# Modulation chunks in a streamed two-layer step: from an eight-matmul fp32r chunk between the products to four fp32 column strips behind them

## The chip, the core and the metric

One program on one core of a Trainium2 chip. The metric is device time in microseconds (us), the median of the runs listed below. The engines are TensorE (PE in the rows; its weight loads are PEld), VectorE (DVE), ScalarE (ACT), GpSimd (POOL) and SyncE (SP, which here issues the weight loads from device memory).

## The reference

Two layers work on 256 tokens (128 context, 128 latent) of width 2048. Ahead of everything a layer needs its modulation vectors; the rest is attention or a Mamba-2 mixer, and an MLP, each scaled, shifted and gated by them:

```python
def ada_mod(cond, w, b):
    m = jax.nn.silu(cond) @ w + b              # w: 2048 x 12288 per layer
    return jnp.split(m[:, None, :], 6, axis=-1)

for i in range(DEPTH):                         # 2 layers
    mp = ada_mod(c_ctx[None, :], mod_w[i], mod_b[i])   # one vector for context tokens
    ms = ada_mod(c, mod_w[i], mod_b[i])                # one vector for latent tokens
    hp = modulate(rms_norm(xp, norm_mix[i]), mp[0], mp[1])
    ...
    xp = xp + mp[2] * op
    ...
    xp = xp + mp[5] * (jnp.square(jax.nn.relu(hp @ mlp_w1[i])) @ mlp_w2[i])
```

All arrays are fp32. The modulation is a product of only two vectors with 2 x 2048 x 12288 weights; the other products have 256 tokens.

## The kernel before

Weights are streamed in chunks of 4 x 128 rows by 512 columns, 1024 KB each, through `raw`, four slots used in turn: chunk T goes to slot T % 4, and SP issues its load when chunk T - 4 has been used up (`lo_ready`, L329 to L332). There are two kinds of chunk. An L chunk belongs to a layer product. An M chunk belongs to the modulation product. Four of a kind (q = 0 to 3) make one output block of 512 columns, a group; in the phases of pattern "LM" a group has four M and four L chunks.

Each chunk, of either kind, is split for fp32r, which keeps fewer bits: ACT writes `w_hi` (two instructions, L436), DVE writes `w_lo` = raw - w_hi (two instructions, L692). Both have two slots, freed by TensorE (`w_read`). For an L chunk TensorE multiplies, per 128-row tile and 128-column block, `w_hi` with 512 columns (the high and low parts of the tokens) and `w_lo` with 256. For an M chunk the stationary operand is a 128-column slice of `cond_w`, of which 4 columns are of use, and `w_hi` and `w_lo` are the moving operands, 512 columns each: eight matmuls (L1089) that all add into `MROW`.

After the four chunks of both kinds ACT copies `MROW` to `m_rows` (L473), four tiny matmuls (L1136, "combining") turn it into columns, and DVE adds the bias (L762). The L result in banks 0 to 3 goes out by ACT (L485, the second 256 columns to `U`), DVE (L782, adds the first 256, which frees the bank through `bank_free`) and a step of its own kind (`finish`). ACT and DVE take their work in program order, and each splits the first chunk of the next group ahead of these copies and adds; the next group's first product waits for `bank_free`.

The order of chunks is fixed by a table:

```python
PAT = {"M": ..., "L": ...,
       "LM": [(t, q) for q in range(4) for t in ("M", "L")]}   # M0 L0 M1 L1 M2 L2 M3 L3
```

The stages: 8 groups of M alone (phase 0); then 12 LM groups (q, k, v), attention, 4 LM groups (wo), and for the first MLP four times 4 LM groups (up) and 4 L groups (down); then 8 LM groups (z), 12 L groups (xbc), the scans, and L groups to the end. So there are 40 LM groups.

Of the kernel before, what the change touches and what calls it, by code (L numbers as in the profile page):

```python
# [56 lines left out]
    "LM": [(t, q) for q in range(4) for t in ("M", "L")],  # L57
# [54 lines left out]
def program(nc, ins, outs):  # L112
# [3 lines left out]
    owner = [p for p in ph for _ in range(p.m * p.n)]  # L116

# [5 lines left out]

    def read_count(T, u):

        p = owner[T]
        return 4 * T + 4 if by_block(p, (T - p.T0) % p.m) else 4 * T + 2 * (u + 1)

    ctx = ExitStack()
    with ctx:  # L130
# [37 lines left out]
        cond_w = sb("cond_w", [P, KT * 4 + P - 4], F32R)  # L168
        cond = cond_w[:, 0:KT * 4].rearrange("p (t v) -> p t v", v=4)
        modA = sb("modA", [P, KT, 2])  # L170
        rbc = sb("rbc", [P, TOK])
        m_rows = sb("m_rows", [4, CH_N])
# [6 lines left out]
        comb = sb("comb", [4, 2])  # L179
# [44 lines left out]
        w_read = sem("w_read")  # L224
        evac = sem("evac")
# [51 lines left out]
        def first_splits(p):  # L277


            if p.pat == "LM":  # L280
                return {0: ((), (2,)), 1: ((), (3, 4)), 2: ((), (5, 6)), 3: ((), (7,))}
            return {0: ((), ()), 1: ((), ()), 2: ((2,), ()), 3: ((3,), ())}

        after_norm = {1, 5, 13, 16, 18}


        @block.sync
        def _(sp):
# [19 lines left out]
            def scan_loads():  # L308
                sp.wait_ge(ac_w, 16)
                sp.wait_ge(w_read, 4 * by_name["wout0"].T0)  # L310
                sp.wait_ge(group_out, G_END["xbc"])
                for g in range(SSM_GROUPS):
                    load_units(g, 0)
                    load_units(g, 1)
                    load_ea(g)

            for p in ph:
                def body(rep, shift, p=p):

                    free, col0 = [], rep * p.width  # L320
                    if not isinstance(shift, int):
                        free = [sp.snap(2 * (p.T0 + rep * p.m + c - RAW_SLOTS + 1) + shift * (2 * p.m))
                                for c in range(p.m)]
                        col0 = sp.snap(rep * p.width + shift * p.width)
# [14 lines left out]
        def _(pool):  # L339
# [3 lines left out]
            pool.dma_start(comb[:, :], c[0:4, 5, 0:2]).then_inc(cin, 16)  # L343
# [32 lines left out]
            pool.wait_ge(w_read, 4 * (by_name["wo"].T0))  # L376
# [14 lines left out]
            pool.wait_ge(w_read, 4 * by_name["wout0"].T0)  # L391
# [25 lines left out]
        def _(act):  # L417
# [8 lines left out]
            def split(T, rate, shift):  # L426

                p = owner[T]
                typ, _q = p.chunks[(T - p.T0) % p.m]
                n = HALF if typ == "M" else CH_KT // 2 * p.width  # L430
                for u in range(2):
                    if u == 0:
                        act.wait_ge(raw_in[T % RAW_SLOTS], 16 * (T // RAW_SLOTS + 1) + shift * (4 * rate))
                    if T >= 2:
                        act.wait_ge(w_read, read_count(T - 2, u) + shift * (4 * rate))
                    nc.scalar.activation(w_hi[:, T % 2, u * n:(u + 1) * n], raw[:, T % RAW_SLOTS, u * n:(u + 1) * n],  # L436
                                         ACT.Copy).then_inc(hi_ready, 1)
# [7 lines left out]
            def phase(k, norm_next=False):  # L445
# [10 lines left out]
                def body(rep, shift):  # L456
                    last = rep == p.n - 1
                    for c in range(1, p.m):
                        if rep or k not in after_norm:
# [3 lines left out]
                    nxt = p.T0 + (rep + 1) * p.m  # L463
                    if nxt < N_CHUNKS:

                        split(nxt, p.m, shift)
                    if "M" in p.pat:
                        mg = p.M0 + rep
                        last_m = p.T0 + rep * p.m + max(c for c in range(p.m) if p.chunks[c][0] == "M")
                        act.wait_ge(w_read, 4 * (last_m + 1) + shift * (4 * p.m))  # L470
                        if mg:
                            act.wait_ge(m_cols, mg + shift)
                        nc.scalar.activation(m_rows[:, :], MROW[0:4, :], ACT.Copy).then_inc(m_rows_in, 1)  # L473
# [3 lines left out]
                    if "L" in p.pat:  # L477
                        gi = p.G0 + rep
                        for b in range(p.width // P):

                            done = 4 * (p.T0 + rep * p.m + p.m - 1) + (b + 1 if p.width == CH_N else 4)
                            act.wait_ge(w_read, done + shift * (4 * p.m))
# [3 lines left out]
                            i.then_inc(evac, 1 if p.width == CH_N else 4)  # L486
                    if last and p.kind in ("z", "xbc"):
# [12 lines left out]
            def norm(g_done, p):  # L500
# [7 lines left out]
                for t in range(4):  # L508
# [3 lines left out]
                    for c in first_splits(p)[t][0] + first_splits(p)[t][1]:  # L512
# [4 lines left out]
            nc.scalar.activation(csil[:, :, :], PAR[:, 0, 96:128].rearrange("p (v t) -> p v t", v=2),  # L517
                                 ACT.Silu).then_inc(cond_in, 1)
            act.wait_ge(cond_in, 1)
            nc.scalar.activation(cond[:, :, 0:2], csil[:, :, :].rearrange("p v t -> p t v"),  # L520
                                 ACT.Copy).then_inc(cond_in, 1)
            split(0, 4, 0)
# [153 lines left out]
        def _(dve):  # L676
# [8 lines left out]
            def split(T, rate, shift):  # L685
                p = owner[T]
                typ, _q = p.chunks[(T - p.T0) % p.m]
                n = HALF if typ == "M" else CH_KT // 2 * p.width
                for u in range(2):
                    dve.wait_ge(hi_ready, 2 * T + u + 1 + shift * (2 * rate))  # L690
                    s = slice(u * n, (u + 1) * n)
                    nc.vector.tensor_tensor(w_lo[:, T % 2, s], raw[:, T % RAW_SLOTS, s], w_hi[:, T % 2, s],  # L692
                                            ALU.subtract).then_inc(lo_ready, 1)

            E2_STEPS = {"w1": 2, "xbc": 2}

            def phase(k):
# [68 lines left out]
                def body(rep, shift):  # L766
                    early = 3 if p.pat == "LM" else 2
                    for c in range(1, p.m):
                        if c == early and rep and "L" in p.pat:
                            finish(rep - 1, shift)  # L770
                        if c == early and rep and "M" in p.pat:
                            mod_bias(rep - 1, shift)
                        if rep or k not in after_norm:
                            split(p.T0 + rep * p.m + c, p.m, shift)
                    nxt = p.T0 + (rep + 1) * p.m
                    if nxt < N_CHUNKS:
# [7 lines left out]
                    if rep == p.n - 1:  # L784
                        if "L" in p.pat:
                            finish(rep, 0)
                        if "M" in p.pat:
                            mod_bias(rep, 0)
# [4 lines left out]
            def norm(layer, scale, shift_, gain, p=None, last=False):  # L793

                k = norms[0]
                norms[0] += 1
                if not last:
# [14 lines left out]
                for t in range(4):  # L812
# [20 lines left out]
                    for c in after:  # L833
# [8 lines left out]
            nc.vector.memset(cond_w[:, KT * 4:].bitcast(F32), 0.0)  # L842
# [5 lines left out]
            dve.wait_ge(cond_in, 2)  # L848
            nc.vector.tensor_tensor(cond[:, :, 2:4], csil[:, :, :].rearrange("p v t -> p t v"), cond[:, :, 0:2],
                                    ALU.subtract).then_inc(cond_in, 1)  # L850
            split(0, 4, 0)
# [215 lines left out]
        def _(pe):  # L1067
            def phase(k, ready):
# [5 lines left out]
                def body(s):  # L1074
                    for c, (typ, q) in enumerate(p.chunks):
                        T = p.T0 + c
                        slot = T % 2
                        if typ == "M":
                            for u in range(2):
                                pe.wait_ge(lo_ready, 2 * T + u + 1 + s * (2 * p.m))  # L1080
                                for kk in range(2):
                                    kt = 2 * u + kk

                                    at = 4 * (4 * q + kt)
                                    lhs = cond_w[:, at:at + P]
                                    for part, w in enumerate((w_hi, w_lo)):
                                        first = q == 0 and kt == 0 and part == 0
                                        last = q == 3 and kt == 3 and part == 1
                                        i = nc.tensor.matmul(MROW[:, :], lhs, w[:, slot, kt * CH_N:(kt + 1) * CH_N],  # L1089
                                                             start=first, stop=last)  # L1090
                                i.then_inc(w_read, 2)
# [23 lines left out]
                        if block_order:  # L1115
                            for b in range(nb):
                                bank_wait(b)
                                if b == 0:
                                    pe.wait_ge(lo_ready, 2 * T + 1 + s * (2 * p.m))
                                    products(b, (0, 1))  # L1120
                                    pe.wait_ge(lo_ready, 2 * T + 2 + s * (2 * p.m))
                                products(b, (2, 3) if b == 0 else range(4)).then_inc(w_read, 4 // nb)
                        else:
                            for u in range(2):
                                pe.wait_ge(lo_ready, 2 * T + u + 1 + s * (2 * p.m))
# [4 lines left out]
                                i.then_inc(w_read, 2)  # L1130
                    if "M" in p.pat:
# [13 lines left out]
            def norm():  # L1145

                for k in range(KT):
# [24 lines left out]
            pe.wait_ge(cond_in, 3)  # L1172
# [208 lines left out]
def constants():  # L1381
# [13 lines left out]
    c[[0, 1, 2, 3], 5, [0, 1, 0, 1]] = 1.0  # L1395
# [19 lines left out]
```

## Time and profile before

| | us |
|---|---|
| median of 3 runs | 3327.42 |
| lowest, highest | 3326.25, 3329.38 |
| the profiled execution: its own time | 3329.38 |
| the profiled execution: span, first to last instruction | 3327.3 |
| TensorE busy in the span | 3118.2 |
| VectorE busy | 2217.1 |
| ScalarE busy | 1682.3 |

The span is 2.1 us shorter than that execution's own time. A matmul's duration in the rows is its whole passage through a pipelined array; what one costs in a stream is the distance between two starts. A plain fp32 matmul leaves two MATMUL records, an fp32r one leaves one.

### The profile page before, as it was taken

How to read it: one execution, taken by the hardware profiler on the slowest of the kernel's cores; microseconds unless marked ns; L12 is line 12 of the kernel's file. 1: busy time of each engine (PE TensorE's matmuls, PEld its weight loads, DVE VectorE, ACT ScalarE, POOL GpSimd, SP SyncE). 2: the span in 40 equal slices, each digit the busy share in tenths (PEclk: the TensorE clock that was granted, in tenths of full speed). 3: DMA queues.
4: the chain of work that ended last, by engine and by line, in shares of the span. 5: the costliest groups of instructions: out<-in, count | busy, mean ns of one | idle time of the engine just before them, and what ended most of it. 6: DMA issues, size and time to landing. Idle time of an engine off the chain costs nothing.

```text
span 3327.3 us, 42457 instructions
## 1 busy us (share of the span) xinstructions
PE 3118.2 (94%) x17357; PEld 2667.0 (80%) x17357; DVE 2217.1 (67%) x2980; ACT 1682.3 (51%) x2217; POOL 44.2 (1%) x71
## 2 busy tenths in 40 slices
PE   6899998989999999999799999966799999999998
PEld 4688887878888888888588888855687888888887
DVE  6866666677667676676666576678766665666565
ACT  5655555555455454454466544476444444444443
POOL 1000000000000000000000000011000000000000
PEclk9999999999999999999799999977899999999999
DMA  9777773757577586684477655566254556555652
GB/s 320 270 263 268 277 265 142 277 202 264 194 250 244 189 276 214 217 273 155 153 267 272 235 184 184 177 189 179 89 178 151 177 180 188 190 184 184 190 188 89
DMA packets 378577, 697.77 MB, mean 210 GB/s; under 512 B 12192, under 2 KB 55392, under 8 KB 377360
## 3 DMA queue, kind: packets, MB, share of 16 engines
q1 hardware_dynamic: 373568, 676.38, 60.3%
q0 software_dynamic: 4816, 18.69, 1.6%
q8 instruction: 137, 2.24, 0.3%
q14 instruction: 56, 0.46, 0.0%
HBM read 686.50 MB, written 8.52 MB: 209 GB/s over the span
## 4 chain that ended last, share of the span: by engine, by line
PE 43%; DVE 5%; DMA 1%; ACT 1%; issue 1%; SPq 1%; POOL 0%; DVEq 0%; ACTq 0%; POOLq 0%
PE bank L1106 26%; PE bank L1105 13%; PE bank L1089 2%; DMA bc_prompt<-ac_scratch 1%; PE bank L1108 1%; SPq L306 1%; PE bank L1351 0%; DVE w_lo L692 0%; DVE bc_prompt L987 0%; DVE xd L953 0%; DVE bc_prompt L943 0%; DVE ROOM L1046 0%; DVE ROOM L1044 0%; DVE ea L1016 0%; DVE SQ L823 0%
## 5 line engine op out<-in xcount | busy, mean ns | idle before, releaser
L692 DVE TENSOR_TENSOR w_lo<-raw,w_hi 128x1024 fp32r<-128x1024 f32 x1256 | 1482.0, 1217 | 713.5 <-ACT w_hi L436 713.4
L436 ACT ACTIVATE w_hi<-raw 128x1024 fp32r<-128x1024 f32 x1256 | 1270.1, 1051 | 1047.5 <-PE bank L1106 1018.3
L1106 PE MATMUL bank<-HL,w_hi 128*128 128x512 f32 x4368 | 1549.6, 401 | 60.1 <-DVE HL L810 28.2
L1105 PE MATMUL bank<-HL,w_lo 128*128 128x256 f32 x4095 | 1162.9, 284 | 24.1 <-DVE HL L810 15.0
L1106 PEld LDWEIGHTS bank<-HL,w_hi 128*128 128x128 f32 x4368 | 814.8, 190 | 240.8 <-DVE HL L810 29.9
L1106 PE MATMUL bank<-HID,w_hi 128*128 128x512 f32 x2560 | 894.2, 398 | 0.3 <-issue 0.3
L1105 PEld LDWEIGHTS bank<-HL,w_lo 128*128 128x128 f32 x4095 | 781.7, 191 | 56.9 <-DVE HL L810 17.1
L1105 PE MATMUL bank<-HID,w_lo 128*128 128x256 f32 x2400 | 675.0, 281 | 0.0
L1106 PEld LDWEIGHTS bank<-HID,w_hi 128*128 128x128 f32 x2560 | 471.1, 188 | 104.5 <-issue 0.7
L1105 PEld LDWEIGHTS bank<-HID,w_lo 128*128 128x128 f32 x2400 | 453.6, 189 | 8.0 <-DVE w_lo L692 0.7
L782 DVE TENSOR_TENSOR U<-bank,U 128x256 f32<-128x256 f32 x433 | 181.6, 422 | 264.8 <-ACT U L485 264.8
L485 ACT ACTIVATE U<-bank 128x256 f32<-128x256 f32 x433 | 165.2, 384 | 347.0 <-PE bank L1106 343.4
L1089 PE MATMUL bank<-w_hi,cond_w 128*128 128x512 f32 x768 | 313.2, 408 | 10.5 <-DVE w_lo L692 9.9
L1089 PE MATMUL bank<-w_lo,cond_w 128*128 128x512 f32 x768 | 305.3, 398 | 0.0
L1089 PEld LDWEIGHTS bank<-w_hi,cond_w 128*128 128x128 f32 x768 | 146.0, 190 | 48.0 <-DVE w_lo L692 20.1
L1089 PEld LDWEIGHTS bank<-w_lo,cond_w 128*128 128x128 f32 x768 | 146.0, 190 | 31.2
L733 DVE SCALAR_TENSOR_TENSOR X<-U,modv,X 128x128 f32<-128x128 f32 x352 | 96.1, 346 | 0.4
L1108 PE MATMUL bank<-HL,w_lo 128*128 128x256 f32 x273 | 78.3, 287 | 0.0
L1108 PEld LDWEIGHTS bank<-HL,w_lo 128*128 128x128 f32 x273 | 54.2, 199 | 11.1
L1136 PEld LDWEIGHTS bank<-comb,m_rows 4*128 4x128 f32 x384 | 46.2, 186 | 18.8 <-issue 9.9
L510 ACT ACTIVATE HL<-SQ 128x1024 fp32r<-128x1024 f32 x16 | 16.9, 1058 | 82.4 <-DVE SQ L828 82.4
L1136 PE MATMUL bank<-comb,m_rows 4*128 4x2 f32 x384 | 50.3, 249 | 5.4 <-ACT m_rows L473 5.4
(202 smaller groups left out, 1343.2 us busy)
## 6 DMA issues: line engine op xcount, KB each, us to landing
raw<-in_mlp_w SPq DMA_DIRECT2D x256, 1024.0 KB, 5.4
raw<-in_mod_w SPq DMA_DIRECT2D x192, 1024.0 KB, 6.4
raw<-in_ssm_w_in SPq DMA_DIRECT2D x80, 1024.0 KB, 5.0
raw<-in_na_wqkv SPq DMA_DIRECT2D x48, 1024.0 KB, 5.1
raw<-in_ssm_w_out SPq DMA_DIRECT2D x32, 1024.0 KB, 5.0
raw<-in_na_wo SPq DMA_DIRECT2D x16, 1024.0 KB, 5.1
bc_prompt<-ac_scratch SPq DMA_DIRECT2D x16, 512.0 KB, 6.0
bc_sample<-ac_scratch SPq DMA_DIRECT2D x16, 512.0 KB, 5.9
```

What stands on the lines that cost most here:

```text
L306: sp.dma_start(ea[64 * h:64 * h + 64, d, :, :], src).then_inc(ea_in, 16)
L436: nc.scalar.activation(w_hi[:, T % 2, u * n:(u + 1) * n], raw[:, T % RAW_SLOTS, u * n:(u + 1) * n], ACT.Copy).then_inc(hi_ready, 1)
L485: i = nc.scalar.activation(U[:, b, :], bank[b][:, TOK:2 * TOK], ACT.Copy)
L510: nc.scalar.activation(HL[:, 4 * t:4 * t + 4, 0:TOK], SQ[:, 4 * t:4 * t + 4, :], ACT.Copy).then_inc(oper_hi, 1)
L692: nc.vector.tensor_tensor(w_lo[:, T % 2, s], raw[:, T % RAW_SLOTS, s], w_hi[:, T % 2, s], ALU.subtract).then_inc(lo_ready, 1)
L733: i = nc.vector.scalar_tensor_tensor(xt, U[:, b, r * SEQ:(r + 1) * SEQ], gt, xt, ALU.mult, ALU.add)
L782: i = nc.vector.tensor_tensor(U[:, b, :], bank[b][:, 0:TOK], U[:, b, :], ALU.add)
L1089: i = nc.tensor.matmul(MROW[:, :], lhs, w[:, slot, kt * CH_N:(kt + 1) * CH_N], start=first, stop=last)
L1105: nc.tensor.matmul(bank[b][:, 0:TOK], lo, a[:, 0:TOK], start=False, stop=False)
L1106: i = nc.tensor.matmul(bank[b][:, :], hi, a, start=first, stop=last)
L1108: i = nc.tensor.matmul(bank[b][:, 0:TOK], lo, a[:, 0:TOK], start=False, stop=False)
L1136: i = nc.tensor.matmul(MCOL[:, 2 * b:2 * b + 2], m_rows[:, b * P:(b + 1) * P], comb[:, :], start=True, stop=True)
```

## The change

An M chunk is no longer split. TensorE reads it as fp32 out of `raw`: per chunk four matmuls, one for each 128-row tile, each with 32 columns of `cond_w` as the stationary operand and its own 32 partitions of `MROW` as the output. A new semaphore `m_read` tells that an M chunk was read; the load that goes to its slot waits for it. In the LM pattern the four M chunks come behind the four L chunks. The combining of a group is put off until after the first chunk of the next group (or to the next norm), and its bias add too. `m_rows` has 128 rows now, and `comb` sums the strips. Splits and their counters concern L chunks alone.

```diff
-    "LM": [(t, q) for q in range(4) for t in ("M", "L")],
+    "LM": [(t, q) for t in ("L", "M") for q in range(4)],
...
+        def split_ahead(k, rep):
+
+            p = ph[k]
+            if rep + 1 < p.n:
+                return p.T0 + (rep + 1) * p.m + first_l(p) if "L" in p.pat else None
+            if k + 1 == len(ph) or (k + 1 in after_norm and first_l(ph[k + 1])):
+                return None
+            return ph[k + 1].T0 + first_l(ph[k + 1])
...
-                            sp.wait_ge(lo_ready, free[c] if free else 2 * (T - RAW_SLOTS + 1))
+                            if typ_of[T - RAW_SLOTS] == "L":
+                                sp.wait_ge(lo_ready, 2 * (nth[T - RAW_SLOTS] + 1))
+                            else:
+                                sp.wait_ge(m_read, nth[T - RAW_SLOTS] + 1)
...
             def split(T, rate, shift):
 
-                p = owner[T]
+                if typ_of[T] == "M":
+                    return
...
-                            for u in range(2):
-                                pe.wait_ge(lo_ready, 2 * T + u + 1 + s * (2 * p.m))
-                                for kk in range(2):
-                                    kt = 2 * u + kk
-
-                                    at = 4 * (4 * q + kt)
-                                    lhs = cond_w[:, at:at + P]
-                                    for part, w in enumerate((w_hi, w_lo)):
-                                        first = q == 0 and kt == 0 and part == 0
-                                        last = q == 3 and kt == 3 and part == 1
-                                        i = nc.tensor.matmul(MROW[:, :], lhs, w[:, slot, kt * CH_N:(kt + 1) * CH_N],
-                                                             start=first, stop=last)
-                                i.then_inc(w_read, 2)
+                            pe.wait_ge(raw_in[T % RAW_SLOTS], 16 * (T // RAW_SLOTS + 1))
+                            if q == 0 and nth[T]:
+
+                                pe.wait_ge(m_rows_in, nth[T] // 4)
+                            for kt in range(CH_KT):
+
+                                at = 2 * (4 * q + kt)
+                                i = nc.tensor.matmul(MROW[32 * kt:32 * kt + 32, :], cond_w[:, at:at + 32],
+                                                     raw[:, T % RAW_SLOTS, kt * CH_N:(kt + 1) * CH_N],
+                                                     start=q == 0, stop=q == 3)
+                            i.then_inc(m_read, 1)
+                            if p.pat == "M" and q == 0:
+                                combine()
...
                     if "M" in p.pat:
-
-                        pe.wait_ge(m_rows_in, p.M0 + 1 + s)
-                        pe.wait_ge(mod_out, p.M0 + 1 + s)
-                        for b in range(4):
-                            i = nc.tensor.matmul(MCOL[:, 2 * b:2 * b + 2], m_rows[:, b * P:(b + 1) * P], comb[:, :],
-                                                 start=True, stop=True)
-                        i.then_inc(m_cols, 1)
+                        m_groups.append(p.M0 + s)
```

The order of the loads on SP, at the start of phase q (`in_na_wqkv` are L chunks, `in_mod_w` M chunks). Before:

```order
L332 DMA raw<-in_mod_w 128x4x512 [waits lo_ready] x29
L332 DMA raw<-in_na_wqkv 128x4x512 [waits lo_ready]
L332 DMA raw<-in_mod_w 128x4x512 [waits lo_ready]
L332 DMA raw<-in_na_wqkv 128x4x512 [waits lo_ready]
L332 DMA raw<-in_mod_w 128x4x512 [waits lo_ready]
```

The same place in the changed kernel:

```order
L349 DMA raw<-in_mod_w 128x4x512 [waits m_read] x28
L349 DMA raw<-in_na_wqkv 128x4x512 [waits m_read] x4
L349 DMA raw<-in_mod_w 128x4x512 [waits lo_ready] x4
L349 DMA raw<-in_na_wqkv 128x4x512 [waits m_read] x4
L349 DMA raw<-in_mod_w 128x4x512 [waits lo_ready] x4
```

The loads alternated; now four of a kind follow each other. All L loads of a group wait for TensorE's reads of the M chunks of the group ahead, each for the one in its own slot.

On TensorE, the boundary between two LM groups of phase q. Before (last product, combining, chunk M0 of the next group, its first L product):

```order
L1106 MATMUL bank<-HL,w_hi 128x512
L1136 MATMUL bank<-comb,m_rows 128x2 [waits mod_out,m_rows_in]
L1136 MATMUL bank<-comb,m_rows 128x2 x3
L1089 MATMUL bank<-w_hi,cond_w 128x512 [waits lo_ready]
L1089 MATMUL bank<-w_lo,cond_w 128x512
L1089 MATMUL bank<-w_hi,cond_w 128x512
L1089 MATMUL bank<-w_lo,cond_w 128x512
L1089 MATMUL bank<-w_hi,cond_w 128x512 [waits lo_ready]
L1089 MATMUL bank<-w_lo,cond_w 128x512
L1089 MATMUL bank<-w_hi,cond_w 128x512
L1089 MATMUL bank<-w_lo,cond_w 128x512
L1106 MATMUL bank<-HL,w_hi 128x512 [waits bank_free,lo_ready,oper]
```

The same boundary in the changed kernel (its products are L1131 to L1134, its M chunks L1112):

```order
L1132 MATMUL bank<-HL,w_hi 128x512
L1112 MATMUL bank<-raw,cond_w 32x512 [waits m_rows_in,raw_in0]
L1112 MATMUL bank<-raw,cond_w 32x512 x3
L1112 MATMUL bank<-raw,cond_w 32x512 [waits raw_in1]
L1112 MATMUL bank<-raw,cond_w 32x512 x3
L1112 MATMUL bank<-raw,cond_w 32x512 [waits raw_in2]
L1112 MATMUL bank<-raw,cond_w 32x512 x3
L1112 MATMUL bank<-raw,cond_w 32x512 [waits raw_in3]
L1112 MATMUL bank<-raw,cond_w 32x512 x3
L1132 MATMUL bank<-HL,w_hi 128x512 [waits bank_free,lo_ready,oper]
```

Between the last product of a group and the first of the next there stood the combining and one M chunk; now there stand all four M chunks, and the combining comes after the next group's first L chunk.

On ACT, the same boundary. Before (the pair that waits for `raw_in0` is the next group's M0):

```order
L436 ACTIVATE w_hi<-raw 128x1024 [waits w_read,raw_in3]
L436 ACTIVATE w_hi<-raw 128x1024 [waits w_read]
L436 ACTIVATE w_hi<-raw 128x1024 [waits w_read,raw_in0]
L436 ACTIVATE w_hi<-raw 128x1024 [waits w_read]
L473 ACTIVATE m_rows<-bank 4x512 [waits m_cols,w_read]
L485 ACTIVATE U<-bank 128x256 [waits group_out,w_read] x4
```

In the changed kernel (the pair that waits for `raw_in0` is the next group's L0):

```order
L453 ACTIVATE w_hi<-raw 128x1024 [waits w_read,raw_in3]
L453 ACTIVATE w_hi<-raw 128x1024 [waits w_read]
L453 ACTIVATE w_hi<-raw 128x1024 [waits w_read,raw_in0]
L453 ACTIVATE w_hi<-raw 128x1024 [waits w_read]
L493 ACTIVATE U<-bank 128x256 [waits group_out,w_read] x4
L501 ACTIVATE m_rows<-bank 128x512 [waits m_cols,m_read]
```

The split of the next group's first chunk stays ahead of the copies out of the banks, and is that of an L chunk now; the copy of `MROW` has moved behind them.

## Rows read from the trace of the kernel before

**Rows 1.** The page's first part: busy time of each engine, share of the span.

```profile
PE 3118.2 (94%) x17357; PEld 2667.0 (80%) x17357; DVE 2217.1 (67%) x2980; ACT 1682.3 (51%) x2217; POOL 44.2 (1%) x71
```

**Rows 2.** Busy time by stretch in LM groups: length, engines, clock, DMA, GB/s.

```profile
172.20:203.40 31.20, 31.20 (x169) 26.52 (x168) 21.08 (x22) 17.91 (x21) 0.00 (x0) 1.00 0.77 271
234.60:515.30 280.70, 280.70 (x1514) 238.45 (x1513) 189.75 (x198) 161.17 (x189) 0.00 (x0) 1.00 0.77 270
```

**Rows 3.** Timeline of TensorE at a group's end: start, duration, instruction.

```profile
202.61 0.28 PE L1105 MATMUL bank<-HL,w_lo 128*128 128x256 f32 x1
...
202.96 0.28 PE L1105 MATMUL bank<-HL,w_lo 128*128 128x256 f32 x1
...
203.40 1.05 PE L1136 MATMUL bank<-comb,m_rows 4*128 4x2 f32 x8
204.38 0.50 PE L1089 MATMUL bank<-w_hi,cond_w 128*128 128x512 f32 x1
204.72 0.39 PE L1089 MATMUL bank<-w_lo,cond_w 128*128 128x512 f32 x1
204.95 0.39 PE L1089 MATMUL bank<-w_hi,cond_w 128*128 128x512 f32 x1
```

**Rows 4.** Timeline: full-width fp32, then two 64-column strips; then their durations (ns).

```profile
2186.53 1.95 PE L1339 MATMUL bank<-ROOM,h0T 128*128 128x128 f32 x16
2188.41 1.09 PE L1310 MATMUL bank<-bc_sample,xd 128*64 128x128 f32 x16
...
L1310 PE MATMUL bank<-bc_sample,xd x256: 272/273/324, 2188.4 to 2322.2; 128*64 128x128 f32 x128
```

**Rows 5.** The page's sixth part: load, engine, count, size, us to landing.

```profile
raw<-in_mlp_w SPq DMA_DIRECT2D x256, 1024.0 KB, 5.4
...
raw<-in_na_wqkv SPq DMA_DIRECT2D x48, 1024.0 KB, 5.1
```

**Rows 6.** Loads of `raw` from 0 to 30 us, the first four issued together.

```profile
DMA to landing us min/median/max: 4.9/10.2/15.9
```

**Rows 7.** Timeline: the end of a chunk's use, the load it lets go.

```profile
182.04 3.50 DVE L692 TENSOR_TENSOR w_lo<-raw,w_hi 128x1024 fp32r<-128x1024 f32 x3 [1.54 <-ACT w_hi L436]
...
185.57 0.37 SPq L332 DMA_DIRECT2D raw<-in_mod_w  x1
```

**Rows 8.** Timeline at the boundary of two L groups whose split was late.

```profile
2387.70 1.99 ACT L436 ACTIVATE w_hi<-raw 128x1024 fp32r<-128x1024 f32 x2
2388.97 2.35 DVE L692 TENSOR_TENSOR w_lo<-raw,w_hi 128x1024 fp32r<-128x1024 f32 x2
...
2391.24 1.41 DVE L782 TENSOR_TENSOR U<-bank,U 128x256 f32<-128x256 f32 x4
...
2391.76 0.76 PE L1106 MATMUL bank<-HL,w_hi 128*128 128x512 f32 x1 [11.02 <-DVE U L782]
```

**Rows 9.** Stretches of one wait of TensorE and after three, columns as above.

```profile
704.30:710.60 6.30, 0.01 (x1) 0.00 (x0) 5.11 (x12) 2.33 (x3) 0.00 (x0) 0.70 0.37 129
710.60:713.70 3.10, 3.07 (x9) 2.67 (x10) 3.10 (x6) 0.62 (x1) 0.00 (x0) 0.50 0.00 0
...
2567.40:2570.50 3.10, 3.10 (x9) 2.64 (x10) 3.07 (x9) 0.00 (x0) 0.00 (x0) 0.50 0.00 0
...
2391.80:2396.40 4.60, 4.60 (x15) 3.92 (x16) 4.60 (x11) 0.87 (x1) 0.00 (x0) 0.50 0.74 236
```

**Rows 10.** Busy time by stretch in phase 0, columns as above.

```profile
26.00:37.00 11.00, 4.28 (x15) 3.10 (x14) 9.88 (x11) 2.24 (x3) 0.00 (x0) 0.73 0.36 97
37.00:117.00 80.00, 72.01 (x298) 50.81 (x297) 69.96 (x67) 63.23 (x67) 0.00 (x0) 0.97 1.04 381
```

**Rows 11.** Phase 0: first M matmul, VectorE's attention bias table, last combining.

```profile
25.77 0.48 PE L1089 MATMUL bank<-w_hi,cond_w 128*128 128x512 f32 x1
...
30.98 2.29 DVE L866 TENSOR_TENSOR biasm<-biasm,win 128x2048 f32<-128x2048 f32 x1
...
118.37 1.05 PE L1136 MATMUL bank<-comb,m_rows 4*128 4x2 f32 x8 [0.68 <-ACT m_rows L473]
```

More of the change, by code:

```diff
@@ L116, in program, with l_done @@
     owner = [p for p in ph for _ in range(p.m * p.n)]
+    typ_of = [p.chunks[c % p.m][0] for p in ph for c in range(p.m * p.n)]
+    nth = [typ_of[:T].count(typ_of[T]) for T in range(N_CHUNKS)]
+    l_chunks = [T for T in range(N_CHUNKS) if typ_of[T] == "L"]
+    def l_done(T):
+        return 4 * sum(t == "L" for t in typ_of[:T])
     def by_block(p, c):
@@ L277, in first_splits, with first_l @@
         def first_splits(p):
-            if p.pat == "LM":
-                return {0: ((), (2,)), 1: ((), (3, 4)), 2: ((), (5, 6)), 3: ((), (7,))}
             return {0: ((), ()), 1: ((), ()), 2: ((2,), ()), 3: ((3,), ())}
         after_norm = {1, 5, 13, 16, 18}
+        def first_l(p):
+            return [t for t, _ in p.chunks].index("L") if "L" in p.pat else None
+        def split_ahead(k, rep):
[5 more added lines that the diff above has]
+            return ph[k + 1].T0 + first_l(ph[k + 1])
         @block.sync
@@ L318, in body @@
                 def body(rep, shift, p=p):
[L320 to L324, printed above, removed]
+                    col0 = rep * p.width
                     for c, (typ, q) in enumerate(p.chunks):
@@ L458, in body @@
                     for c in range(1, p.m):
-                        if rep or k not in after_norm:
+                        if (rep or k not in after_norm) and c != first_l(p):
                             split(p.T0 + rep * p.m + c, p.m, shift)
@@ L462, in body @@
                         silu(rep - 1, shift)
-                    nxt = p.T0 + (rep + 1) * p.m
-                    if nxt < N_CHUNKS:
+                    nxt = split_ahead(k, rep)
+                    if nxt is not None:
                         split(nxt, p.m, shift)
[L467 to L473, printed above, removed]
                     if last and norm_next:
@@ L486, in body @@
                             i.then_inc(evac, 1 if p.width == CH_N else 4)
+                    if "M" in p.pat:
+                        mg = p.M0 + rep
+                        last_m = p.T0 + rep * p.m + max(c for c in range(p.m) if p.chunks[c][0] == "M")
+                        act.wait_ge(m_read, nth[last_m] + 1)
+                        if mg:
+                            act.wait_ge(m_cols, mg)
+                        nc.scalar.activation(m_rows[:, :], MROW[:, :], ACT.Copy).then_inc(m_rows_in, 1)
                     if last and p.kind in ("z", "xbc"):
@@ L796, in norm @@
                 norms[0] += 1
+                for last_bias in mod_waits:
+                    last_bias()
+                mod_waits.clear()
                 if not last:
@@ L1067, in _, with combine @@
         def _(pe):
+            m_groups = []
+            def combine():
+                for mg in m_groups:
+                    pe.wait_ge(m_rows_in, mg + 1)
+                    pe.wait_ge(mod_out, mg + 1)
+                    for b in range(4):
+                        i = nc.tensor.matmul(MCOL[:, 2 * b:2 * b + 2], m_rows[:, b * P:(b + 1) * P], comb[:, :],
+                                             start=True, stop=True)
+                    i.then_inc(m_cols, 1)
+                m_groups.clear()
             def phase(k, ready):
```

96 lines of the change are left out of this document (48 added, 48 removed).

## The prediction

> **What bounds the kernel now.** I read the page's first part, then the LM stretches by window, then TensorE's timeline inside one group, because the change touches nothing but the M chunks, and 40 of their 48 groups are LM groups. TensorE is busy 3118.2 of 3327.3 us [rows 1]. In the LM groups it never pauses: 31.20 us of 31.20, and nine further groups take 280.7 us, 31.2 us each; VectorE works 21.1 us of a group, ScalarE 17.9, and the DMA share is 0.77 [rows 2]. So an LM group lasts as long as its matmuls, and splits taken from VectorE and ScalarE give nothing there. The group consists of: 64 pairs of products, one starting every 0.35 us (202.61, 202.96), 22.5 us; one combining, 203.40 to 204.38, 1.0 us; four M chunks of eight matmuls, one every 0.23 us (204.72, 204.95), 1.87 us a chunk, 7.5 us in all [rows 3]. Sum 31.0. Phase 0 is different: 97 GB/s for 11 us, in which VectorE works on the attention's bias table until 33.3 and the next split must wait, then 381 GB/s at a DMA share of 1.04 [rows 10, 11]: DMA bounds it.
>
> **An M chunk in the new form.** Plain fp32 with 512 columns does not occur before. Full-width fp32 with 128 columns: 16 records in 1.95 us, the last lasting some 0.27 as the strips' records do, so one every (1.95 - 0.27) / 15 = 0.112 us [rows 4]. A matmul has two records, so with 512 columns it takes about 2 x 4 x 0.112 = 0.90 us, and a chunk of four 3.6 us if they go one after another. That is twice the 1.87 of today. But two alternating strips of 64 columns make a record every (1.09 - 0.27) / 15 = 0.055 us, exactly half [rows 4]: strips run side by side. Bounds: 3.6 us (no overlap), 1.8 us (two at a time), 0.9 us (four). I take 0.9, because the nearest row shows its full factor, without loss. The Trainium skill, TensorEngine Tiling (Array Packing), section Theoretical Speedup, also gives up to 4 for 32 columns; this case shows only 2 of it. The skill's TensorE: Matmul & The Clock Gate, section Measured speedup vs the span model, measured 3.07 for four tiles by rows; by that, an estimate, a chunk is 1.17 us and the total below 11 us more.
>
> So TensorE's own work in a group falls from 31.2 to about 22.5 + 1.0 + 3.9 = 27.4 us (0.3 for the change of width and the drain: 0.09 between the two lines of rows 4 beyond the usual distance, and a record's 0.27 less its 0.11). If that were all, 40 groups would give 152 us back.
>
> **What the new order makes late.** A load may start only when the chunk four places ahead has been used. L0 of the next group goes to the slot of M0, and M0 is read only when TensorE has finished L3. Before, the chunk behind a group's end was an M0 whose load had been let go by an earlier split. From the end of L3 the chain is now:
> - M0 read: 0.9 + 0.3 = 1.2 us.
> - SP issues L0's load: 0.05 us. The release by a split took 0.03 (182.04 + 3.50 = 185.54, issue at 185.57) [rows 7].
> - Landing: 5.1 us, 5.4 for the MLP weights [rows 5]. The three loads issued right behind do not delay it: of the first four, issued together, one landed after 4.9 us, the last after 15.9 [rows 6].
> - ScalarE's wake-up: 0.1 us.
> - Split, copies, adds. ScalarE and VectorE have the split of L0 in their queues ahead of the bank copies and adds, so `bank_free` for the old group's banks comes after it. The same sequence stands before once: split 2387.70, first product 2391.76, 4.06 us [rows 8].
>
> Sum: 10.5 us from the end of L3 to the next product. The M chunks cover 3.6 + 0.3 of it; TensorE idles some 6.6 us. L1 to L3 land 2.7 us apart (1.05 MB at 381 GB/s [rows 10]) against 5.6 us of products each, so they are not late. The combining now stands behind L0, with its rows long copied: 1.0 us as before. VectorE's bias add waits for it, and only the splits of L2 and L3 stand behind that; L2 is needed 5.6 us later, for 2.4 us of splitting [rows 8]. Nothing.
>
> Period of a group: 22.5 + 1.0 + 10.5 = 34.0 us against 31.2: 2.8 us more, in all 40 groups 112 us. (Where no LM group follows, the same 10.5 us falls on the next phase's first chunk, and a phase's first LM group starts without M chunks ahead of it; over the phases that evens out.) Bounds of the chain: 10.0 (landing 4.9, nothing for switch and drain) to 11.4 us (a chunk of 1.8): 92 to 148 us.
>
> **The clock.** A wait of 6.3 us at 704.30 is followed by 3.1 us of products at granted 0.50, that is 1.2 instead of 2.4 GHz; the ones that end at 2567.4 and 2391.8 by 3.1 and 4.6 us [rows 9]. Mean 3.6 us at half speed, 1.8 us lost per restart. 38 of the 40 groups are followed by products at once (not v's last, not wo's last): 68 us. Bounds: nothing, if a wait of 6.6 us after strips leaves the clock up, and 38 x 2.3 = 87 us. The skill's page on the clock gate (section HAM oscillation, how this bites in real kernels) tells of the same: short bursts of matmuls between DMA waits pay the half clock each time. It speaks against this change, and rows 9 agree.
>
> **Phase 0.** M chunks no longer wait for VectorE. TensorE can read M0 at 25.8 us, when its first M matmul stands today [rows 11]; the slots fill again at once, and the 97 GB/s stretch goes. 28 loads of 2.7 us from 26.9 and 2.4 for the last landing end near 105 us, the last combining near 106.4 instead of 118.4: 12 us gained. Bounds 8 to 16. With four at a time TensorE needs some 4.9 us per group there, under the 10.8 that four loads take.
>
> **Sum**, against the profiled execution's own 3329.4 (2.0 above the median): 3329.4 + 112 + 68 - 12 = 3497 us.
>
> **Rivals.**
> 1. *The clock stays up, or falls seldom.* For it: not each short gap lowers it, and the strips keep TensorE busy up to the wait. Against: rows 9. Time 3429.
> 2. *Strips run two at a time* (1.8 us a chunk). For it: two is all that rows 4 show. Chain 11.4, period 34.9, 3.7 x 40 = 148; with the clock 3533.
> 3. *No overlap of strips with 512 columns* (3.6 us). The M chunks take 14.6 us and hide the chain; no idle, no clock loss. Period 38.1, 6.9 x 40 = 276; in phase 0 a group takes 15.4 instead of 10.8, 37 us less the 11 of the idle stretch: 3632. Against: the halved distance in rows 4.
> 4. *Faster: the load of L0 is not late.* Then a group takes 27.4 us, and 3329.4 - 152 - 12 = 3165. It decides where the stretch from L3's end to the next product is under 31.2 + 12/40 - 22.5 - 1.0 = 8.0 us, the clock left aside. Against: 1.2 for M0's read and 4.06 for split and adds leave 2.7 us for a 1 MB landing, and no load of that size has landed under 4.9 [rows 5, 6]. The slot rule is in the code, not in a measurement.
>
> **How the numbers follow.** The forecast 0.70, rival 1 0.10, rival 2 0.11, rival 3 0.05, rival 4 0.04. The first three lie between 3429 and 3533; with the bounds of landing and clock the range is 3420 to 3545, which leaves out rivals 3 and 4. Differences under 0.2% (6.7 us) are about what a measurement of this kernel can't tell from none. Slower 0.95, same 0.01, faster 0.04.
>
> **What would show it.** In the changed kernel's profile: LM groups some 34 to 36 us apart; between the last M matmul and the next L product a TensorE wait of 6 to 7 us, put down to the add that frees the bank; SP waiting for TensorE's read of M0 and not for VectorE; records of the strips four to a start; a granted 0.50 for some 3 us after each wait; phase 0's last combining near 106 us; VectorE some 450 us less busy, without use. Wrong would be: strip records one after another (rival 3), a wait under 4 us, or L0's load issued before M0's matmuls.

## The result and the profile after

| | us |
|---|---|
| before, median of 4 runs | 3326.84 (3324.54 to 3329.38) |
| changed, median of 4 runs | 3497.78 (3496.96 to 3502.67) |
| ratio | 1.0517, 95% interval 1.0498 to 1.0535 |
| changed, the profiled execution: its own time, span | 3496.96, 3495.2 |

Slower by 171 us; between the two profiled executions 3496.96 - 3329.38 = 167.6 us, where the sum of the prediction said 168. The first part of the page, against [rows 1]:

```profile
PE 3011.9 (86%) x17357; PEld 2491.7 (71%) x17357; DVE 1761.6 (50%) x2595; ACT 1291.8 (37%) x1832; POOL 43.9 (1%) x71
```

TensorE is busy for 106 us less, VectorE for 456 and ScalarE for 390, and the kernel takes longer: in the LM groups, where TensorE never paused before, it now waits. The same kind of stretches as in [rows 2], here a single LM group and then eight, after them two waits, each with the products behind it, and last the products behind a third wait (columns: length, PE, PEld, DVE, ACT, POOL busy, granted clock, DMA share, GB/s):

```profile
197.20:233.60 36.40, 29.86 (x173) 23.54 (x175) 11.44 (x14) 9.71 (x13) 0.00 (x0) 0.91 0.65 232
268.80:554.80 286.00, 233.75 (x1345) 185.84 (x1344) 91.75 (x112) 77.68 (x104) 0.00 (x0) 0.89 0.66 235
237.20:244.10 6.90, 0.02 (x1) 0.05 (x1) 2.87 (x4) 3.95 (x8) 0.00 (x0) 0.72 1.05 396
244.10:247.10 3.00, 3.00 (x9) 2.62 (x10) 3.00 (x5) 1.51 (x2) 0.00 (x0) 0.51 1.05 387
308.40:315.00 6.60, 0.14 (x5) 0.10 (x1) 2.91 (x4) 4.00 (x8) 0.00 (x0) 0.77 1.05 397
315.00:318.70 3.70, 3.70 (x12) 3.22 (x13) 3.65 (x6) 1.47 (x2) 0.00 (x0) 0.50 1.08 393
207.40:212.90 5.50, 5.48 (x18) 4.72 (x19) 3.74 (x6) 1.56 (x2) 0.00 (x0) 0.50 1.05 387
```

Eight groups take 286.0 us, 35.75 each, where they took 31.2; TensorE is busy for 29.22 of them and idle for 6.53. Behind each of the three waits the products run at a granted 0.50 (0.51 once), which is 1.2 of 2.4 GHz, for 3.0, 3.7 and 5.5 us. Next the timeline of one such boundary, from the end of L3's products to the next group's first (weight loads, products that only repeat and other lines that the chain does not need are left out):

```profile
233.23 0.40 PE L1132 MATMUL bank<-HL,w_hi 128*128 128x512 f32 x1
233.56 3.64 PE L1112 MATMUL bank<-raw,cond_w 128*32 128x512 f32 x32
234.68 2.94 SPq L349 DMA_DIRECT2D raw<-in_na_wqkv  x4
240.15 2.00 ACT L453 ACTIVATE w_hi<-raw 128x1024 fp32r<-128x1024 f32 x2 [16.73 <-DMA raw<-in_na_wqkv]
241.24 2.36 DVE L704 TENSOR_TENSOR w_lo<-raw,w_hi 128x1024 fp32r<-128x1024 f32 x2 [16.56 <-ACT w_hi L453]
242.06 1.18 ACT L493 ACTIVATE U<-bank 128x256 f32<-128x256 f32 x4
...
243.51 1.41 DVE L796 TENSOR_TENSOR U<-bank,U 128x256 f32<-128x256 f32 x4
...
244.08 0.77 PE L1132 MATMUL bank<-HL,w_hi 128*128 128x512 f32 x1 [6.88 <-DVE U L796]
```

It reads from top to bottom as a chain. M0 is read, SP issues the load of L0 1.12 us after M0's first matmul, ScalarE begins the split 5.47 us after that, and the product comes 3.93 us after the split began: 10.52 us from 233.56 to 244.08. Over the 37 boundaries of this trace at which a product follows at once, the same stretch takes 10.0 to 10.9 us, 10.3 in the mean. The four M chunks themselves last 3.64 us. The waits of TensorE and of SP, over the whole span (total us, times, longest):

```profile
PE bank L1132 <- DVE U L796: 259.7, 39, 10.9
...
SPq L349 <- DVE w_lo L704: 2493.6, 431, 59.6
SPq L349 <- PE bank L1112: 528.5, 192, 24.5
```

39 waits of TensorE are put down to the add that frees the bank. That is the last link of the chain and not its cause: VectorE had stood still for 16.56 us, until the split of a load that came late.

### The profile page after: what moved, and what is told of

The parts are those of the page before. It is cut to its first block and busy times, and to the rows that moved or that the text cites. A ratio compares the mean times of both kernels' runs of the same rounds, so it can differ in the third digit from the quotient of the medians.

```text
span 3495.2 us, 41543 instructions
## 1 busy us (share of the span) xinstructions
PE 3011.9 (86%) x17357; PEld 2491.7 (71%) x17357; DVE 1761.6 (50%) x2595; ACT 1291.8 (37%) x1832; POOL 43.9 (1%) x71
## 5 line engine op out<-in xcount | busy, mean ns | idle before, releaser
L1132 PE MATMUL bank<-HL,w_hi 128*128 128x512 f32 x4368 | 1588.9, 412 | 254.0 <-DVE U L796 213.9
L704 DVE TENSOR_TENSOR w_lo<-raw,w_hi 128x1024 fp32r<-128x1024 f32 x872 | 1036.4, 1215 | 1204.1 <-ACT w_hi L453 1204.1
L453 ACT ACTIVATE w_hi<-raw 128x1024 fp32r<-128x1024 f32 x872 | 893.4, 1052 | 1639.2 <-PE bank L1132 975.8
L1131 PE MATMUL bank<-HL,w_lo 128*128 128x256 f32 x4095 | 1174.4, 287 | 25.3 <-DVE HL L827 23.8
L1132 PEld LDWEIGHTS bank<-HL,w_hi 128*128 128x128 f32 x4368 | 840.0, 197 | 455.8 <-issue 249.7
L1131 PEld LDWEIGHTS bank<-HL,w_lo 128*128 128x128 f32 x4095 | 798.5, 195 | 47.0 <-DVE HL L827 27.2
L1131 PE MATMUL bank<-HID,w_lo 128*128 128x256 f32 x2400 | 678.7, 283 | 0.0
L1131 PEld LDWEIGHTS bank<-HID,w_lo 128*128 128x128 f32 x2400 | 458.0, 191 | 7.8
L1112 PE MATMUL bank<-raw,cond_w 128*32 128x512 f32 x1536 | 198.4, 652 | 18.4 <-DMA raw<-in_mod_w 18.4
L1112 PEld LDWEIGHTS bank<-raw,cond_w 128*32 128x32 f32 x1536 | 44.2, 113 | 133.7 <-issue 83.5
L1134 PE MATMUL bank<-HL,w_lo 128*128 128x256 f32 x273 | 91.7, 336 | 0.0
L1134 PEld LDWEIGHTS bank<-HL,w_lo 128*128 128x128 f32 x273 | 68.9, 253 | 15.3
L1089 PEld LDWEIGHTS bank<-comb,m_rows 128*128 128x128 f32 x384 | 56.1, 214 | 27.9 <-ACT m_rows L501 15.6
L1089 PE MATMUL bank<-comb,m_rows 128*128 128x2 f32 x384 | 52.9, 260 | 12.9 <-ACT m_rows L501 12.9
L501 ACT ACTIVATE m_rows<-bank 128x512 f32<-128x512 f32 x48 | 29.4, 613 | 78.1 <-PE bank L1112 78.1
```

The lines of the kernel that those rows point to most:

```text
L453: nc.scalar.activation(w_hi[:, k % 2, u * n:(u + 1) * n], raw[:, T % RAW_SLOTS, u * n:(u + 1) * n], ACT.Copy).then_inc(hi_ready, 1)
L501: nc.scalar.activation(m_rows[:, :], MROW[:, :], ACT.Copy).then_inc(m_rows_in, 1)
L704: nc.vector.tensor_tensor(w_lo[:, k % 2, s], raw[:, T % RAW_SLOTS, s], w_hi[:, k % 2, s], ALU.subtract).then_inc(lo_ready, 1)
L1112: i = nc.tensor.matmul(MROW[32 * kt:32 * kt + 32, :], cond_w[:, at:at + 32], raw[:, T % RAW_SLOTS, kt * CH_N:(kt + 1) * CH_N], start=q == ...
L1131: nc.tensor.matmul(bank[b][:, 0:TOK], lo, a[:, 0:TOK], start=False, stop=False)
L1132: i = nc.tensor.matmul(bank[b][:, :], hi, a, start=first, stop=last)
```

## The experiments

All but the control are edits of the changed kernel. For the interleaved order, the fifth slot, the idle matmuls and the copies ahead of the split the kernel before stood at 3329.11 us (median of 7), for the other four at 3326.88 (median of 13); the ratios are to these.

**M chunks between the L chunks again.** This keeps the strips and the fp32 M chunks and undoes only the order (and, with it, the place of the copy into `m_rows`).

```diff
-    "LM": [(t, q) for t in ("L", "M") for q in range(4)],
+    "LM": [(t, q) for q in range(4) for t in ("M", "L")],
...
+            if p.pat == "LM":
+                return {0: ((), ()), 1: ((), (3,)), 2: ((), (5,)), 3: ((), (7,))}
...
-                            act.wait_ge(w_read, 4 * nth[p.T0 + rep * p.m + 3] + (b + 1 if p.width == CH_N else 4))
+                            act.wait_ge(w_read, 4 * nth[p.T0 + rep * p.m + p.m - 1] + (b + 1 if p.width == CH_N else 4))
...
-                        if c == 2:
+                        if c == (4 if p.pat == "LM" else 2):
```

> The fp32 strips and the late combining are kept; the order of chunks alone is put back to M0 L0 M1 L1 M2 L2 M3 L3 (and the copy of MROW stands ahead of the bank copies again, since M3 comes before L3). Slot theory (the next group's first L load waits for TensorE's read of M0, and its landing and splitting stand on the path): loads are early again, no wait at the group's end, a group takes 22.5 + 1.0 + 4 x (0.86 + 0.3) = 28.1 us instead of 31.2 before; 3329 - 124 - 6 (what phase 0 gained) = about 3200. Rival (the strips themselves let the clock fall, or the group is bound elsewhere): 0.50 stretches of 3 to 4 us stay in each group, 3270 or more.

Measured: 3161.46 us (3159.35 to 3171.41), ratio 0.9501 [0.9484, 0.9518]. Eight LM groups:

```profile
194.30:418.20 223.90, 223.90 (x1347) 169.14 (x1345) 93.54 (x112) 78.33 (x104) 0.00 (x0) 1.00 0.85 302
```

27.99 us a group, never idle, clock 1.00. So the strips are worth what TensorE saves on them, and the loss belongs to the order of the chunks. The total is about 39 us better than expected. The period and phase 0 explain some 6 of that. Another 13.6 us are waits that TensorE has in the kernel before at the starts of four later LM phases and does not have here, 2.50 us at each of the last three up phases and 6.07 at z. There the chunk that is split ahead of the bank copies and adds is M0, and L0's split comes behind them; here it is L0 that is split ahead. In the waits of the kernel before these stand with a fifth, of 0.3 us, as:

```profile
PE bank L1106 <- issue: 13.9, 5, 6.1
```

What is left, some 19 us, was not followed.

**A fifth slot for `raw`**, with the order of the change. L0's load then goes to the slot of L3, which is let go by L3's split, ahead of the M chunks.

```diff
-RAW_SLOTS = 4
+RAW_SLOTS = 5
...
         PAR = sb("PAR", [P, 5, P])
+        place[0] -= 4 * (P - 16)
...
+        at_flip = place[0]
         flip = sb("flip", [P, P])
...
-        w_end = sb("w_end", [P, P])
+        w_end = sb("w_end", [P, P], offset=at_flip)
```

The other lines only make room for the slot.

> The changed kernel, with five slots for raw chunks instead of four (two small tables moved to make the room). The first L load of the next group now waits for the split of L3, two chunks earlier, and no longer for the read of M0. Slot theory: the wait of 6.5 us goes, a group takes 22.5 + 1.0 + 3.7 = 27.2 us, 3329 - 160 - 6 = about 3165. Rival (what is late is the release of the banks behind the split, or the fixed length of a load, not the slot): little changes, 3450 to 3500.

Measured: 3147.24 us (3144.80 to 3149.67), ratio 0.9453 [0.9439, 0.9467]. Eight groups, 27.19 us each:

```profile
196.80:414.30 217.50, 217.50 (x1347) 171.19 (x1345) 92.59 (x113) 79.03 (x105) 0.00 (x0) 1.00 0.85 310
```

Everything of the change is still in this kernel, and the wait is gone with one more slot. The period is the expected one; the total is some 18 us better than expected, of which the same 13.6 us of waits between the phases are a part. That is the cause by its removal: not the place of the M chunks, not the put-off combining, but the load that M0 holds back.

**The fifth slot in the kernel before**, as a control, with the same edit.

> The kernel before, with five slots. Slot theory: no load is late there outside phase 0, where one more MB can be under way in the idle stretch, 2.7 us at most: 3325, no change that can be told. Rival (five slots help by themselves, whatever the M chunks are): well below 3320.

Measured: 3331.06 us (10 runs, 3326.13 to 3333.36), ratio 1.0008 [0.9998, 1.0017]. The slot alone is worth nothing that can be told from the spread, as was expected of a kernel whose LM groups have no wait [rows 2].

**Idle matmuls in the wait**, which keep TensorE at work and change nothing in the chain. They compute nothing that is used.

```diff
+                    if p.pat == "LM":
+                        for _ in range(26):
+                            nc.tensor.matmul(STAT[:, 0:P], ident[:, :], ident[:, :], start=True, stop=True)
                     if "M" in p.pat:
                         m_groups.append(p.M0 + s)
```

> The changed kernel, with 26 matmuls of the identity by itself (128 columns, fp32, into a bank that is unused there) behind each LM group's M chunks, some 5.8 us of work inside the wait of 6.5 us. Nothing else starts earlier. Slot theory with 1.8 us lost to the clock at each of 38 restarts: the clock stays at 1.00, the period falls from 35.8 to 34.0 us, 3497 - 68 = about 3429. Rival (the half clock costs little there, the chain is longer than it was worked out): 3480 to 3500.

Measured: 3414.34 us (3413.64 to 3423.02), ratio 1.0261 [1.0246, 1.0276]. One boundary (the idle matmuls are the 52 records of L1163), and nine groups:

```profile
230.41 3.64 PE L1112 MATMUL bank<-raw,cond_w 128*32 128x512 f32 x32
...
233.99 6.07 PE L1163 MATMUL bank<-ident 128*128 128x128 f32 x52
...
240.64 0.47 PE L1132 MATMUL bank<-HL,w_hi 128*128 128x512 f32 x1 [0.59 <-DVE U L796]
...
196.66:498.87 302.21, 296.56 (x1982) 245.41 (x1981) 103.19 (x126) 87.70 (x117) 0.00 (x0) 1.00 0.71 251
```

The chain is untouched: over the same 37 boundaries it takes 10.4 us in the mean, against 10.3 in the changed kernel. With the clock at 1.00 a group still takes 33.58 us, 2.4 more than before: the chain alone, with the clock taken out. The clock's part of the loss is 3497.78 - 3414.34 = 83 us. Rival 1, in which the clock stays up (3429), described this kernel and not the changed one.

**Copies and adds ahead of the split.** In LM phases ScalarE and VectorE empty the banks first and split L0 afterwards, so `bank_free` no longer hangs on the load.

```diff
                     nxt = split_ahead(k, rep)
-                    if nxt is not None:
+                    if nxt is not None and p.pat != "LM":
                         split(nxt, p.m, shift)
...
                             i.then_inc(bank_free, 1 if p.width == CH_N else 4)
+                    if nxt is not None and p.pat == "LM":
+                        split(nxt, p.m, shift)
```

(The same two edits stand on ScalarE's side, behind the increment of `evac`.)

> The changed kernel; in LM groups ACT's bank copies and DVE's adds stand ahead of the split of the next group's first chunk instead of behind it. Slot theory: the stretch from the load's landing to the first product shrinks from 4.06 us to 1.0 + 1.2 + 0.1 us, 1.7 us less in 39 boundaries, the wait 4.8 us, clock loss much as before: 3497 - 66 = about 3431. Rival (the late bank release is the cause, the load is not): the wait goes nearly altogether, 3250 or less.

Measured: 3437.90 us (3433.15 to 3440.46), ratio 1.0323 [1.0306, 1.0340]. The boundary:

```profile
229.90 3.64 PE L1116 MATMUL bank<-raw,cond_w 128*32 128x512 f32 x32
...
230.42 0.42 DVE L798 TENSOR_TENSOR U<-bank,U 128x256 f32<-128x256 f32 x1 [0.99 <-ACT U L493]
231.03 2.94 SPq L349 DMA_DIRECT2D raw<-in_na_wqkv  x4
...
236.28 2.00 ACT L453 ACTIVATE w_hi<-raw 128x1024 fp32r<-128x1024 f32 x2 [5.89 <-DMA raw<-in_na_wqkv]
237.37 2.36 DVE L706 TENSOR_TENSOR w_lo<-raw,w_hi 128x1024 fp32r<-128x1024 f32 x2 [6.52 <-ACT w_hi L453]
...
238.69 0.76 PE L1136 MATMUL bank<-HL,w_hi 128*128 128x512 f32 x1 [5.16 <-issue]
```

From the split's begin to the product it is 2.41 us instead of 3.93, and 60 us of the loss go with that: 1.5 us in each of 40 groups. The remaining wait of 5.16 us ends with the landing (5.25 us from the issue to the split) and the split's first half. The theory that the banks come free too late, and that the load does not matter, falls here: the last add, which frees the last bank, was done at 230.84, 7.9 us ahead of the product, and the wait stayed. The profile calls this wait "issue"; what ended it is the first `w_lo` of L0, which was under way from 237.37 to about 238.6.

**The M chunks between L1 and L2.** The block of four M chunks stays together, away from the group's end.

```diff
-    "LM": [(t, q) for t in ("L", "M") for q in range(4)],
+    "LM": [("L", 0), ("L", 1)] + [("M", q) for q in range(4)] + [("L", 2), ("L", 3)],
...
+            a, b = (6, 7) if p.pat == "LM" else (2, 3)
+            return {0: ((), ()), 1: ((), ()), 2: ((a,), ()), 3: ((b,), ())}
```

(A further line makes ScalarE's bank copies wait for the group's last chunk, which is L3 now.)

> The changed kernel with the order L0 L1 M0 M1 M2 M3 L2 L3. Slot theory: the wait moves with M0, since L2's load now needs M0's slot: from the end of L1 1.2 + 0.05 + 5.1 + 0.1 + 2.3 (high and low of the first half, no bank adds here) = 8.7 us, 5.0 us of it not covered; the group's end is free; with 1.8 us for the clock the period is 34.0 us, 3329 + 112 - 6 = about 3435. Rival (the wait belongs to the group's end, to the banks and their copies): it goes, 3165 to 3200.

Measured: 3433.57 us (3432.89 to 3437.51), ratio 1.0321 [1.0306, 1.0337]. One boundary and the waits of TensorE:

```profile
217.11 3.64 PE L1113 MATMUL bank<-raw,cond_w 128*32 128x512 f32 x32
218.24 2.94 SPq L350 DMA_DIRECT2D raw<-in_na_wqkv  x4
223.40 2.00 ACT L454 ACTIVATE w_hi<-raw 128x1024 fp32r<-128x1024 f32 x2 [15.48 <-DMA raw<-in_na_wqkv]
...
225.86 0.55 PE L1132 MATMUL bank<-HL,w_lo 128*128 128x256 f32 x1 [5.11 <-DVE w_lo L705]
...
PE bank L1132 <- DVE w_lo L705: 203.3, 39, 6.1
```

The wait moves with the block: it now stands ahead of L2, on L2's split, again 39 times. The boundary of the groups has nothing to do with it, apart from the 1.5 us of copies and adds.

**All four matmuls of an M chunk in the same strip**, so that no two can run side by side. The four add into partitions 0 to 31 of `MROW`, which sums them there.

```diff
-                                i = nc.tensor.matmul(MROW[32 * kt:32 * kt + 32, :], cond_w[:, at:at + 32],
+                                i = nc.tensor.matmul(MROW[0:32, :], cond_w[:, at:at + 32],
                                                      raw[:, T % RAW_SLOTS, kt * CH_N:(kt + 1) * CH_N],
-                                                     start=q == 0, stop=q == 3)
+                                                     start=q == 0 and kt == 0, stop=q == 3 and kt == 3)
```

(Two further lines make the copy into `m_rows` and the combining use these 32 rows alone.)

> The changed kernel, but the four matmuls of an M chunk all use the same 32 columns and add into the same 32 partitions, so that none can run beside another. If strips side by side are what makes a chunk cheap: one record every 0.43 us, a chunk 3.44 us, M chunks 14.1 us of a group, which just covers the chain of 13.0 us; period 22.5 + 1.0 + 14.1 = 37.6 us and no clock loss, phase 0 at 14.8 us a group instead of 10.85; 3329 + 6.4 x 40 + 26 = about 3611, slower though the wait is gone. Rival (a 32-column matmul is cheap by itself): 3480 to 3510, as the changed kernel.

Measured: 3607.69 us (3605.51 to 3612.83), ratio 1.0845 [1.0828, 1.0861]. The M chunks of a group with what follows, and eight groups:

```profile
197.96 13.92 PE L1112 MATMUL bank<-raw,cond_w 128*32 128x512 f32 x32
...
211.81 0.50 PE L1132 MATMUL bank<-HL,w_hi 128*128 128x512 f32 x1
...
197.96:499.98 302.02, 302.02 (x1345) 191.79 (x1344) 92.49 (x112) 78.50 (x104) 0.00 (x0) 1.00 0.67 223
```

13.92 us instead of 3.64, no wait, clock 1.00, 37.75 us a group. This is rival 3's world as the prediction described it: M chunks long enough to cover the whole chain, and slower for all that.

**A better start for the five-slot kernel.** TensorE takes the first M group ahead of its wait for the tokens, and in phase 0 the copy into `m_rows` stands ahead of the next split. Only TensorE's lines are shown.

```diff
+            pe.wait_ge(cond_in, 1)
+            phase(0, None, range(1))
             pe.wait_ge(xin, 32)
...
-            pe.wait_ge(cond_in, 1)
-            phase(0, None)
+            phase(0, None, range(1, 8))
```

> The changed kernel with five slots, and two edits in phase 0: its first group stands ahead of TensorE's transposes of the tokens (so the slots are free some 8 us earlier), and the last copy of MROW stands ahead of ACT's split of q's first chunk, which waits for a load (some 4 us). 3147 - 12 = about 3135. If phase 0 is bound by DMA throughput from the first byte, the first edit gives nothing: 3143.

Measured: 3146.30 us (3144.02 to 3149.23), ratio 0.9456 [0.9442, 0.9470]: no better than 3147.24 where 3135 was expected; the other case that was named, 3143, is nearer. The last combining of phase 0 did come earlier, at 107.17 instead of 110.83 us. But the loads were not held back in the stretch that this edit fills; the five-slot kernel without it:

```profile
16.00:26.00 10.00, 4.76 (x23) 4.77 (x24) 3.42 (x7) 0.23 (x1) 0.99 (x2) 1.00 1.03 342
```

At a DMA share of 1.03 there was nothing to win by starting the matmuls sooner, and of the 3.7 us of the combining 1.6 were left at the first L product of q, at 127.89 instead of 129.49.

## Why the prediction was right, step by step

- **The chain from L3's end.** Foretold 10.5 us, measured 10.52: M0 read and load issued 1.12 (foretold 1.25), landing and wake-up 5.47 (5.2), split to product 3.93 (4.06). That is the boundary shown; the mean over 37 is 10.3. The wait put down to the bank's add, SP's wait for M0 and a wait of 6 to 7 us all stand in the rows. That it is the load is shown by the fifth slot, which removes the wait and leaves all else of the change; that the bank's add is only the last link is shown by the copies ahead of the split.
- **Strips side by side.** Foretold 3.6 + 0.3 us for four chunks, measured 3.64. One strip against four gives 13.92 / 3.64 = 3.8, with the drain at the end of either in it. In the stream the weight loads show the distance of two records, four at a time in the changed kernel and one at a time in the one-strip kernel:

```profile
234.44 0.13 PEld L1112 LDWEIGHTS bank<-raw,cond_w 128*32 128x32 f32 x4 [0.30 <-issue]
234.87 0.13 PEld L1112 LDWEIGHTS bank<-raw,cond_w 128*32 128x32 f32 x4 [0.30 <-issue]
...
198.41 0.11 PEld L1112 LDWEIGHTS bank<-raw,cond_w 128*32 128x32 f32 x1 [0.32 <-issue]
198.84 0.11 PEld L1112 LDWEIGHTS bank<-raw,cond_w 128*32 128x32 f32 x1 [0.32 <-issue]
```

Every 0.43 us in both, so a chunk (two records to a matmul) takes 0.86 us against 3.44, a factor of 4.0. Rivals 2 and 3 fall; the terms of rival 3, added again, give 3631 and not 3632. The Trainium skill, TensorEngine Tiling (Array Packing), section Theoretical Speedup, gives up to 4 for 32 columns; the runs now agree with it for fp32.
- **The clock.** The mechanism was right, the price a little low. Foretold 1.8 us per restart, 68 us; measured 83 by the filled wait, 2.2 for each of 38. The profile says 2.0: TensorE is busy 29.22 us in a group of the changed kernel and 27.19 in a group of the five-slot kernel, which has the same work at a clock of 1.00. The three waits of [rows 9] were followed by 3.1, 3.1 and 4.6 us at half speed, 3.6 in the mean. In the changed kernel these stretches last from 2.8 to 6.0 us over its 37 waits with a product behind them, 4.4 in the mean, so 2.2 us are lost at each: three waits were too few for the mean. (It is 37 and not 38, since z's last group is not followed by a product at once either.)
- **The period without the clock.** Foretold 34.0, measured 33.58, so 0.4 us too much, of which the chain (10.3 in the mean, not 10.5) is a part; over 40 groups this takes 17 us off and so cancels the clock's excess of 15. That the total came out within 1 us of the forecast is in part luck.
- **Phase 0.** The term that was mis-sized: foretold 12 us gained, measured 118.37 - 112.34 = 6.0. The end of phase 0 in the changed kernel:

```profile
107.11 1.93 PE L1112 MATMUL bank<-raw,cond_w 128*32 128x512 f32 x8 [0.78 <-DMA raw<-in_mod_w]
109.80 2.00 ACT L453 ACTIVATE w_hi<-raw 128x1024 fp32r<-128x1024 f32 x2 [10.93 <-DMA raw<-in_na_wqkv]
...
111.71 0.58 ACT L501 ACTIVATE m_rows<-bank 128x512 f32<-128x512 f32 x1
...
112.34 1.87 PE L1089 MATMUL bank<-comb,m_rows 128*128 128x2 f32 x8 [3.30 <-ACT m_rows L501]
```

The last M chunk was through at 109.04, some 3 us later than foretold: its load was there at 107.11, where the step has about 105, and it took 1.93 us, at a granted 0.50, where the step has 0.9. The combining then waited 3.30 us, and 2.67 of them, up to the copy's start at 111.71, the step left out: the copy into `m_rows` stands in ScalarE's queue behind the split of the first L chunk of q, and that split waits for its load. The prediction named this very order for the groups and did not apply it to phase 0. The stretch behind phase 0 cost 167.6 + 6.0 = 173.6 us where 180 were foretold; 40 x (35.75 - 31.2) would be 182, and about 178 with the clock's 2 us in 38 groups only, so some 4 to 8 us came back between the phases. The 13.6 us of waits that the interleaved kernel lost against the kernel before are gone in the changed kernel too; what took part of them back was not followed.
- **Rival 4, faster**, did not occur, but its time was near: 3165 us if the load is not late, 3161 and 3147 measured where it was made so in two ways.

## What to carry to other kernels

When a step between two heavy steps is made short, look at what its length covered: here 7.5 us of M chunks spread over the group were replaced by 3.6 us in one block, behind which a load of 5 us had to be issued, landed and split. With N buffers used in turn, a load starts when the user N places ahead is done, so a run of N short users in a row leaves the next long one nothing to hide behind; one more buffer, or short and long users in turn, turned 5% lost into 5% gained here. A wait's price is the wait plus the half clock behind it, here 6.5 and 2.0 us in each group.

## What the runs showed of the hardware

Four fp32 strips of 32 columns run without loss beside each other: a chunk of four 128x512 matmuls takes 0.86 us against 3.44 one after another.

In phase 0 the strips ran at the lower clock, although TensorE was idle for little of the time. A stretch of it in the changed kernel, and one of the one-strip kernel:

```profile
80.00:105.00 25.00, 21.85 (x97) 6.58 (x101) 0.50 (x3) 1.19 (x2) 0.00 (x0) 0.50 1.05 387
...
60.00:100.00 40.00, 38.47 (x106) 11.41 (x106) 0.50 (x3) 1.17 (x2) 0.00 (x0) 1.00 0.80 260
```

Busy 21.85 of 25 us, granted 0.50; before, with full-width matmuls, 72.01 of 80 us were granted 0.97 [rows 10]. It is not that matmuls of 32 columns let the clock fall by themselves: one after another they were granted 1.00, over 38.47 busy of 40 us. Between these two kernels both the work in a given time and the waits for a load differ, and which of them decides no run here takes apart. But for the last chunk it costs nothing in phase 0 of the changed kernel, because the DMA bounds that stretch (share 1.05). Two chunks in the trace take 1.93 us each at that clock (rows at 85.42 and 88.16), so part of the 21.85 us is itself due to it.

Changing between widths costs little. The interleaved kernel changes eight times in a group, the five-slot one twice, and their groups differ by 27.99 - 27.19 = 0.80 us, an estimated 0.13 us for each of six further changes, if nothing else differs between them.
